# The first group's gate projections as side work of the last stick-breaking units

## The chip, the cores and the metric

The kernel runs on all 8 cores of one Trainium2 chip. Each core does two of the 16 sequences with a full copy of the weights, and no core waits for another. The metric is the device time in microseconds of the slowest core, lower is better. A core has TensorE (PE: matmuls; weight loads are listed as PEld), VectorE (DVE), ScalarE (ACT), GpSimd (POOL) and SyncE (SP). SP and POOL issue the transfers; those of POOL also convert f32 to bf16 on the way.

## The reference, cut to what matters

```python
h = rms_norm(x, ln_mix_pre)
proj = h @ w_in      # -> c_q, c_kv, k_r, sb_qkv, q_m, gate_logits (3 x 1024 columns)
o_mla = causal_softmax_attention(...)     # 8 heads, low-rank q and kv, rotary part
o_sb = stick_breaking_attention(...)      # 8 heads of 64
# z = q k * scale;  log_keep = log_sigmoid(-z) under the strict causal mask
# a = exp(log_sigmoid(z) + reverse exclusive cumsum(log_keep));  o = a v
o_mem = memory_cross_attention(...)       # 4 heads of 128, 256 memory tokens
gates = sigmoid(gate_logits + b_gate)     # 3 gates per channel
merged = sum(gates[i] * (o_i @ w_branch_out[i]) for i in range(3))
x = x + rms_norm(merged @ w_out, ln_mix_post)
h = rms_norm(x, ln_mlp_pre)
x = x + rms_norm(square(relu(h @ w_mlp_up)) @ w_mlp_down, ln_mlp_post)
```

BATCH 16, SEQ 2048, D_MODEL 1024, D_FF 4096, one layer.

## The kernel before, in words

A core's 4096 tokens are eight groups of 512 (`TG`), n = 0 to 7, four to a sequence. Three phases follow one another.

**Attention (`phase_a`).** The work of a group is a list of units (`units_of`): first the stick-breaking units, for four pairs of heads and each block of 128 keys from the last backwards, then four memory units, then the MLA units. Group n has 4(n mod 4)+4 key blocks, so groups 3 and 7 have 64 stick-breaking units, the most. A unit that covers the diagonal has fewer live columns than 512 (128, 256, 384, 512 at the opening of a head pair). On TensorE a stick-breaking unit is two score matmuls (line 453), two value matmuls (487), and four with triangular or constant matrices that form the cumulative sum (513, 517); on ScalarE it is `first_exp` (line 676), `logs` (668) and, once the cumulative sum is in, `last_exp` (656), each over two heads at once; on VectorE the running sum (853, 855). The loop over i runs ahead: TensorE issues scores of unit i+2, values of i and sums of i+1. The scores of i+2 wait for the last exponential of unit i, whose PSUM slot they take.

What is not attention is side work: a generator per engine (`side`, woven in by `Weave`) that goes on by some matmuls after each unit. While group n's units run, the side work is the input projection of group n+1 (`project`: 18 chunks of 128 columns of w_in through `chunk`, line 354, then value rows and small products), and the turning of group n+2's normalized rows. TensorE's share per unit is a quota: `WHOLE` = 228 matmuls over the stick-breaking units, in proportion to the live columns. The projection's results go to two PSUM banks (ring `pj`), and VectorE takes them out. Chunk weights come through four buffers (`wch`) that POOL fills (line 903) in the order of `chunks()`, each load waiting for the matmuls that read its buffer before. For n = 7 there is no side work at all. The normalized, turned rows hT of each group are also stored to a scratch tensor H (`store_rows`), the outputs of the three branches to O (`store`).

**Gates (`phase_c`).** Per group and 128-column block `eb` (8) and branch `br` (3): 8 gate matmuls (line 1115) with `wg[eb]` and hT from H, 4 branch matmuls (1119) with `wb[eb]` and `og` from O, in six PSUM banks taken in turn; ScalarE's sigmoid of the gate (1150) into `gt`; VectorE's product of gate and branch (1186) in place; POOL's two adds per block (1226, 1232) into `merged`. ScalarE may write a set of `gt` (there are two) once the merge two blocks before is done (`s_mg`). In blocks 0 to 3 of group n the output projection of group n-1 (1103) follows; it needs all eight merges. VectorE begins the phase only when the attention's last store is done and the vector `gbc` is loaded (`attention.finished`, then a load of SP). The weights `wg`, `wb` and `wout` are loaded by POOL (1207, 1209, 1211) when the attention's own weights and stores are dead (`weights_dead`), which is at the start of group 7's units: they go where the attention's weights were.

**MLP (`phase_d`).** Up and down matmuls in units of 256 tokens, TensorE-bound to the end.

## Time and profile before

| | us |
|---|---|
| device time, median of 3 runs | 3258.24 |
| lowest of the 3 | 3254.26 |
| profiled execution, device time | 3264.13 |
| profiled execution, span of its slowest core (core 2) | 3262.6 |
| spans of the 8 cores | 3240.5 to 3262.6 |

The span runs from the first to the last instruction of a core; the device time is 1.5 us more. Times in the rows below are in microseconds from the span's start. The granted clock is a share of full speed: 1.00 is 2.4 GHz and 0.50 is 1.2 GHz, a mean over a stretch lies between.

### The profile page before, as it was taken

How to read it: one execution, taken by the hardware profiler on the slowest of the kernel's cores; microseconds unless marked ns; L12 is line 12 of the kernel's file. 1: busy time of each engine (PE TensorE's matmuls, PEld its weight loads, DVE VectorE, ACT ScalarE, POOL GpSimd, SP SyncE). 2: the span in 40 equal slices, each digit the busy share in tenths (PEclk: the TensorE clock that was granted, in tenths of full speed). 3: DMA queues.
4: the chain of work that ended last, by engine and by line, in shares of the span. 5: the costliest groups of instructions: out<-in, count | busy, mean ns of one | idle time of the engine just before them, and what ended most of it. 6: DMA issues, size and time to landing. Idle time of an engine off the chain costs nothing.

```text
span 3262.6 us, 50913 instructions; the slowest of 8 cores (3240.5 to 3262.6 us)
## 1 busy us (share of the span) xinstructions
PE 2892.6 (89%) x16873; PEld 1389.5 (43%) x17136; DVE 1153.4 (35%) x2072; ACT 1768.4 (54%) x2653; POOL 473.9 (15%) x422
## 2 busy tenths in 40 slices
PE   4789888888898878876689999999899999999997
PEld 1333233233233323221124444444466666666665
DVE  2553434224325343411212333333433434343332
ACT  2358798899766779878883232323323333232322
POOL 1101010010010101010002343434410101010101
PEclk9899999999998999977799999999999999999999
DMA  8634254151343915044012232223610101010010
GB/s 160 113 67 89 58 93 66 43 75 30 78 72 85 116 46 78 14 77 72 1 46 84 67 109 85 84 84 130 224 68 27 53 27 53 27 44 35 27 40 27
DMA packets 102279, 226.11 MB, mean 69 GB/s; under 512 B 6800, under 2 KB 42768, under 8 KB 99984
## 3 DMA queue, kind: packets, MB, share of 16 engines
q0 software_dynamic: 49952, 91.73, 17.4%
q1 hardware_dynamic: 52080, 131.11, 11.9%
q8 instruction: 152, 2.49, 0.3%
q14 instruction: 95, 0.78, 0.1%
HBM read 243.23 MB, written 71.30 MB: 96 GB/s over the span
## 4 chain that ended last, share of the span: by engine, by line
PE 73%; ACT 12%; issue 8%; DVE 4%; DMA 3%; POOL 0%; ACTq 0%; POOLq 0%; DVEq 0%; SPq 0%; another core or an unknown queue 0%
PE ps L1394 14%; PE ps L1426 13%; PE ps L1115 10%; PE ps L354 5%; PE ps L1119 5%; PE ps L1103 3%; ACT t_aT L656 3%; PE ps L517 3%; PE ps L513 3%; ACT t_ef L676 3%; PE ps L453 2%; PE ps L497 2%; PE ps L464 2%; PE ps L487 2%; ACT t_scr L668 2%
## 5 line engine op out<-in xcount | busy, mean ns | idle before, releaser
L1394 PE MATMUL ps<-t_h2T,t_wup 128*128 128x256 bf16 x4096 | 523.0, 273 | 0.5 <-ACT t_rl L1447 0.5
L1447 ACT ACTIVATE t_rl<-ps 128x256 bf16<-128x256 f32 x512 | 194.3, 383 | 590.9 <-PE ps L1394 575.2
L1426 PE MATMUL ps<-t_wdn,t_uT 128*128 128x512 bf16 x1936 | 498.6, 379 | 5.9
L1394 PEld LDWEIGHTS ps<-t_h2T,t_wup 128*128 128x128 bf16 x4096 | 399.5, 98 | 138.8 <-issue 0.7
L1510 DVE TENSOR_TENSOR t_uT<-t_rl 128x256 bf16<-128x256 bf16 x512 | 213.4, 424 | 570.6 <-ACT t_rl L1447 538.9
L1115 PE MATMUL ps<-t_hTc,t_wg 128*128 128x512 bf16 x1503 | 359.6, 379 | 1.9 <-issue 0.3
L1150 ACT ACTIVATE t_gt<-ps,t_cols 128x512 f32<-128x512 f32 x192 | 131.7, 687 | 406.5 <-PE ps L1115 406.4
L676 ACT ACTIVATE t_ef<-ps 128x1024 f32<-128x1024 f32 (+2 forms) x320 | 285.8, 893 | 121.2 <-PE ps L457 106.3
L658 ACT ACTIVATE t_aT<-ps 128x1024 bf16<-128x1024 f32 (+1 forms) x352 | 311.0, 903 | 70.9 <-PE ps L471 31.0
L656 ACT ACTIVATE t_aT<-ps 128x1024 bf16<-128x1024 f32 (+2 forms) x320 | 286.6, 896 | 87.3 <-PE ps L517 84.0
L354 PE MATMUL ps<-t_hT,t_wch 128*128 128x512 bf16 (+1 forms) x1180 | 293.0, 383 | 42.5 <-DMA t_wch<-w 20.6
L668 ACT ACTIVATE t_scr<-t_ef 128x1024 bf16<-128x1024 f32 (+2 forms) x320 | 295.8, 925 | 0.0
L855 DVE TENSOR_TENSOR t_scr<-t_scr 128x1024 bf16<-128x1024 bf16 (+3 forms) x256 | 152.1, 594 | 348.0 <-PE ps L517 342.9
L1186 DVE TENSOR_TENSOR t_gt<-ps,t_gt 128x512 f32<-128x512 f32 x192 | 132.1, 690 | 380.1 <-PE ps L1119 346.9
L1426 PEld LDWEIGHTS ps<-t_wdn,t_uT 128*128 128x128 bf16 x2048 | 200.4, 98 | 143.5
L453 PE MATMUL ps<-t_sbq,t_sbk 64*128 64x512 bf16 (+3 forms) x640 | 124.6, 379 | 127.6 <-ACT t_aT L656 121.0
L903 POOL DMA_DIRECT2D t_wch<-w x144 | 76.7, 533 | 1108.3 <-PE ps L354 1052.9
L1115 PEld LDWEIGHTS ps<-t_hTc,t_wg 128*128 128x128 bf16 x1536 | 150.2, 98 | 181.1 <-issue 0.2
L1586 POOL TENSOR_TENSOR t_x<-t_x,t_zc 128x1024 f32<-128x1024 f32 x32 | 89.9, 2829 | 795.5 <-DVE t_zc L1527 795.5
L1119 PE MATMUL ps<-t_og,t_wbr 128*128 128x512 bf16 x755 | 195.3, 379 | 2.6 <-DVE t_gt L1186 1.9
L354 PEld LDWEIGHTS ps<-t_hT,t_wch 128*128 128x128 bf16 x1216 | 118.2, 100 | 184.0 <-issue 69.0
L517 PE MATMUL ps<-t_scr,t_cmat 128*128 128x512 bf16 (+3 forms) x623 | 183.9, 378 | 6.7 <-ACT t_scr L668 5.2
(135 smaller groups left out, 3182.4 us busy)
## 6 DMA issues: line engine op xcount, KB each, us to landing
t_wch<-w POOLq DMA_DIRECT2D x144, 256.0 KB, 4.7
t_rx<-x SPq DMA_DIRECT2D x32, 512.0 KB, 6.5
out<-t_rx SPq DMA_DIRECT2D x32, 512.0 KB, 3.3
t_x<-out SPq DMA_DIRECT2D x16, 1024.0 KB, 5.1
out<-t_x SPq DMA_DIRECT2D x16, 1024.0 KB, 4.0
t_og<-oscr SPq DMA_DIRECT2D x8, 1536.0 KB, 10.5
...
```

Source lines behind the costliest of these rows:

```text
L354: i = e.matmul(ps[:, 6 + slot, 0:ncols], wch[wi % NW][:, k, :], hT[:, k, 0:ncols], start=k == 0, stop=k == 7)
L517: m = e.matmul(ps[:, 2 * slot + i2, c0:TG], c["tneg"], lp[q % 2][:, i2, c0:TG], start=False, stop=True, skip_group_check=True)
L656: e.activation(out=aT[i % 3][:, :, c0:TG], in_=z, func=AF.Exp)._wait_ge(s_cum, sb0[i] + 1).then_inc(s_a, 1)
L658: e.activation(out=aT[i % 3][:, :, c0:TG], in_=z, func=AF.Exp, scale=MSCALE if kind == "mem" else ASCALE)._wait_ge(s_z, i + 1).then_inc(s_ ...
L668: e.activation(out=lp[q % 2][:, :, c0:TG], in_=ef[q % 2][:, :, c0:TG], func=AF.Ln, bias=1.0)._wait_ge(s_e, q + 1).then_inc(s_l, 1)
L676: e.activation(out=ef[q % 2][:, :, c0:TG], in_=ps[:, 2 * (i % 2):2 * (i % 2) + 2, c0:TG], func=AF.Exp)._wait_ge(s_z, i + 1).then_inc(s_e, 1)
L1115: i = e.matmul(ps[:, slot, :], wg[eb][:, br, k, :], hT[n % 2][:, k, :], start=k == 0, stop=k == 7)
L1119: i = e.matmul(ps[:, slot, :], wb[eb][:, br, k, :], og[n % 2][:, br * 4 + k, :], start=k == 0, stop=k == 3)
L1394: m = e.matmul(ps[:, slot, 0:UT], wup[f // 4][:, k, (f % 4) * 128:(f % 4 + 1) * 128], h2T[n % 2][:, k, :], start=k == 0, stop=k == 7)
L1426: m = e.matmul(ps[:, 4 + z, :], uT[j % NU_T][:, tb * 128:(tb + 1) * 128], wdn[f // 4][:, f % 4, half * 512:(half + 1) * 512], start=f == 0 ...
L1447: e.activation(out=rl[i % 3][:], in_=ps[:, slot, 0:UT], func=AF.Relu).then_inc(ub.free[slot], 1)
L1510: e.tensor_tensor(out=uT[i % NU_T][:], in0=rl[i % 3][:], in1=rl[i % 3][:], op=ALU.mult).then_inc(s_u, 1)
```

## The change

The gate projections of group 0 (24 chunks of 8 matmuls) become TensorE's side work of group 7, under a quota of 192 matmuls over its stick-breaking units. SP loads hT of group 0 back from H before that. POOL loads the 24 chunks of gate weights through the four chunk buffers. VectorE copies each result in f32 out of PSUM into `g0[eb]`, which lies where `wg[eb]` will be. In the gates phase group 0 has only branch matmuls; ScalarE takes its sigmoids from `g0`, and POOL issues the load of `wg[eb]` after the merge of each block of group 0, once the three sigmoids have read `g0[eb]`. `wb` and `wout` are loaded when the last chunk's matmuls are done. Group 0's hT is not loaded for the phase. The attention's buffers are laid out anew, so that dead ones lie under `g0` and no live one under `wb`. The diff, with the table of addresses cut:

```diff
--- before.py
+++ after.py
@@ -187,43 +187,46 @@
     NSLOT, NW = 5, 4
 
 
+
-    wch = [at("wch%d" % i, [128, 8, 128], BF16, 2.25 + 2 * i) for i in range(NW)]
-    w1v = at("w1v", [128, 8, 512], BF16, 10.25)
-    hT = at("hT", [128, 8, TG], BF16, 18.25)
-    wuq = at("wuq", [128, 3, 1024], BF16, 26.25)
...
+    wuq = at("wuq", [128, 3, 1024], BF16, 2.25)
+    wch = [at("wch%d" % i, [128, 8, 128], BF16, 8.25 + 9 * i) for i in range(NW)]
...
+    w1v = at("w1v", [128, 8, 512], BF16, 37.25)
+    hT = at("hT", [128, 8, TG], BF16, 74.25)
...
+    g0 = [at("g0_%d" % i, [128, 3, TG], F32, 2.25 + 9 * i) for i in range(8)]
     cq, ckv = cqkv[:, 0:3, :], cqkv[:, 3:5, :]
 
 
@@ -241,7 +244,7 @@
     s_w = [sem(nc, c["sems"], "s_wch%d" % i) for i in range(NW)]
     s_cast = sem(nc, c["sems"], "s_cast")
     s_w1v, s_pos = sem(nc, c["sems"], "s_w1v"), sem(nc, c["sems"], "s_pos")
-    s_hst = sem(nc, c["sems"], "s_hst")
+    s_hst, s_h0 = sem(nc, c["sems"], "s_hst"), sem(nc, c["sems"], "s_h0")
     s_ost = {k: [sem(nc, c["sems"], "s_ost_%s%d" % (k, i)) for i in range(2)] for k in ("sb", "mem", "mla")}
     s_ss, s_ln, s_rstd, s_hn = (sem(nc, c["sems"], n) for n in ("s_ss", "s_ln", "s_rstd", "s_hn"))
     s_rq, s_cq, s_rope, s_cs = (sem(nc, c["sems"], n) for n in ("s_rq", "s_cq", "s_rope", "s_cs"))
@@ -297,6 +300,8 @@
             if n % NG == 0:
                 for j in range(4):
                     yield ("mk", n // NG, j), d["wmk"][j]
+        for j in range(24):
+            yield ("gt", j), d["wg"][j]
 
     WORDER = {key: i for i, (key, _) in enumerate(chunks())}
     VLOADS = {("v", 0): 1, ("mv", 0): 2, ("v", 1): 3, ("v", 2): 3, ("v", 3): 3, ("v", 4): 3, ("mv", 1): 4, ("v", 5): 5,
@@ -435,6 +440,11 @@
                     yield from memory((n + 1) // NG)
             if n + 2 < NQ:
                 yield from turn(("x", n + 2), 4, 2, place(n) + 10)
+            if n == NQ - 1:
+                yield ("mm", 0)
+                e.wait_ge(s_h0, 16)
+                for j in range(24):
+                    yield from chunk(("gt", j), TG)
 
         def scores(i):
             kind, n, hp, kb, c0, opens, closes = U[i]
@@ -539,7 +549,7 @@
                 by_step[i] = complete
                 continue
             if i < after_sb[n]:
-                quota = -(-WHOLE * live(n, i + 1) // live(n, after_sb[n]))
+                quota = -(-(WHOLE if n + 1 < NQ else 192) * live(n, i + 1) // live(n, after_sb[n]))
             else:
                 quota = WHOLE + 4 * (i - after_sb[n] + 1)
 
@@ -839,6 +849,14 @@
                     yield from memory((n + 1) // NG, n)
             if n + 2 < NQ:
                 yield from prepare(n + 2, place(n), n)
+            if n == NQ - 1:
+                for j in range(24):
+                    yield ("fill", pj.at[("gt", j)][1], 0)
+                    if j == 12:
+                        for kind in ("sb", "mem", "mla"):
+                            e.wait_ge(s_ost[kind][(NQ - 2) % 2], 16 * NQ // 2)
+                    slot, z = bank(("gt", j))
+                    e.tensor_copy(out=g0[j // 3][:, j % 3, :], in_=z).then_inc(pj.free[slot], 1)
 
         def added(i):
             _, n, hp, kb, c0, opens, closes = U[i]
@@ -1014,6 +1032,10 @@
                     e.wait_ge(s_ost["mem"][i], 16 * NQ // 2)
                 e.wait_ge(s_ost["mla"][0], 16 * NQ // 2)
                 gates.load(e, 0)
+            if n == NQ - 2:
+                e.wait_ge(pj.full, pj.at[("v", NQ - 1, 3)][1])
+                e.wait_ge(s_hst, 16 * NQ)
+                e.dma_start(out=hT[:], in_=d["H"][0]).then_inc(s_h0, 16)
             if n >= 0:
                 store("mla", n, 0, qn[n % 2])
 
@@ -1037,14 +1059,20 @@
 
     def weights_dead(e):
 
-        slot, _, value = pj.at[("uv", NQ - 1, 3)]
-        e.wait_ge(pj.free[slot], value)
+        e.wait_ge(pj.full, pj.at[("gt", 23)][1])
         e.wait_ge(s_hst, 16 * NQ)
         for kind in ("sb", "mem", "mla"):
             e.wait_ge(s_ost[kind][(NQ - 2) % 2], 16 * NQ // 2)
 
+    def early_gates(e):
+
+        for j in (22, 23):
+            slot, _, value = pj.at[("gt", j)]
+            e.wait_ge(pj.free[slot], value)
+
     a = Phase()
     a.tensor, a.scalar, a.vector, a.gpsimd, a.sync = tensor, scalar, vector, gpsimd, sync
+    a.early_gates, a.g0 = early_gates, g0
     a.finished, a.weights_dead, a.bank_free, a.s_cast = finished, weights_dead, bank_free, s_cast
     return a
 
@@ -1069,7 +1097,9 @@
 
     gb = Ring(nc, c["sems"], "cgb", 6)
     yb = Ring(nc, c["sems"], "cyb", 1)
-    s_wgb = [sem(nc, c["sems"], "s_cw%d" % i) for i in range(8)]
+    s_wg = [sem(nc, c["sems"], "s_cwg%d" % i) for i in range(8)]
+    s_wb = [sem(nc, c["sems"], "s_cwb%d" % i) for i in range(8)]
+    s_g0 = sem(nc, c["sems"], "s_cg0")
     s_wout, s_gbc = sem(nc, c["sems"], "s_cwout"), sem(nc, c["sems"], "s_cgbc")
     s_og = [sem(nc, c["sems"], "s_cog%d" % i) for i in range(2)]
     s_rx = [sem(nc, c["sems"], "s_crx%d" % i) for i in range(2)]
@@ -1105,15 +1135,18 @@
             i.then_inc(yb.full, 1)
 
         for n in range(NQ):
-            e.wait_ge(s_og[n % 2], 32 * (n // 2 + 1))
+            e.wait_ge(s_og[n % 2], 32 * (n // 2 + 1) - 16 * (1 - n % 2))
             for eb in range(8):
                 if n == 0:
-                    e.wait_ge(s_wgb[eb], 32)
+                    e.wait_ge(s_wb[eb], 16)
+                if n == 1:
+                    e.wait_ge(s_wg[eb], 16)
                 for br in range(3):
-                    slot = take_bank(("g", n, eb, br))
-                    for k in range(8):
-                        i = e.matmul(ps[:, slot, :], wg[eb][:, br, k, :], hT[n % 2][:, k, :], start=k == 0, stop=k == 7)
-                    i.then_inc(gb.full, 1)
+                    if n:
+                        slot = take_bank(("g", n, eb, br))
+                        for k in range(8):
+                            i = e.matmul(ps[:, slot, :], wg[eb][:, br, k, :], hT[n % 2][:, k, :], start=k == 0, stop=k == 7)
+                        i.then_inc(gb.full, 1)
                     slot = take_bank(("b", n, eb, br))
                     for k in range(4):
                         i = e.matmul(ps[:, slot, :], wb[eb][:, br, k, :], og[n % 2][:, br * 4 + k, :], start=k == 0,
@@ -1143,12 +1176,18 @@
             for eb in range(8):
                 for br in range(3):
                     cc = C_BG + br * 8 + eb
-                    slot, full, _ = gb.at[("g", n, eb, br)]
-                    e.wait_ge(gb.full, full)
                     if br == 0:
                         wait(e, s_mg, 8 * n + eb - 1)
-                    e.activation(out=gt[eb % 2][br][:], in_=ps[:, slot, :], func=AF.Sigmoid,
-                                 bias=cols[:, cc:cc + 1]).then_inc(gb.free[slot], 1)
+                    if n == 0:
+                        if eb == br == 0:
+                            attention.early_gates(e)
+                        e.activation(out=gt[eb % 2][br][:], in_=attention.g0[eb][:, br, :], func=AF.Sigmoid,
+                                     bias=cols[:, cc:cc + 1]).then_inc(s_g0, 1)
+                    else:
+                        slot, full, _ = gb.at[("g", n, eb, br)]
+                        e.wait_ge(gb.full, full)
+                        e.activation(out=gt[eb % 2][br][:], in_=ps[:, slot, :], func=AF.Sigmoid,
+                                     bias=cols[:, cc:cc + 1]).then_inc(gb.free[slot], 1)
                     if n and br == 1 and 1 <= eb < 5:
                         y_square(n - 1, eb - 1)
                 if n and eb == 4:
@@ -1178,10 +1217,13 @@
         for n in range(NQ):
             for eb in range(8):
                 for br in range(3):
-                    gslot, _, gafter = gb.at[("g", n, eb, br)]
                     slot, full, _ = gb.at[("b", n, eb, br)]
                     e.wait_ge(gb.full, full)
-                    e.wait_ge(gb.free[gslot], gafter)
+                    if n == 0:
+                        e.wait_ge(s_g0, 3 * eb + br + 1)
+                    else:
+                        gslot, _, gafter = gb.at[("g", n, eb, br)]
+                        e.wait_ge(gb.free[gslot], gafter)
                     g_ = gt[eb % 2][br]
                     e.tensor_tensor(out=g_[:], in0=ps[:, slot, :], in1=g_[:], op=ALU.mult).then_inc(gb.free[slot], 1)
                     if n and br == 0 and 1 <= eb < 5:
@@ -1204,10 +1246,8 @@
     def gpsimd(e, mlp):
         attention.weights_dead(e)
         for eb in range(8):
-            e.dma_start(out=wg[eb][:], in_=d["wg"][eb * 3:(eb + 1) * 3].rearrange("c p k m -> p c k m"),
-                        max_dma_last_dim=4096).then_inc(s_wgb[eb], 16)
             e.dma_start(out=wb[eb][:], in_=d["wb"][eb].rearrange("i p k m -> p i k m"),
-                        max_dma_last_dim=4096).then_inc(s_wgb[eb], 16)
+                        max_dma_last_dim=4096).then_inc(s_wb[eb], 16)
         e.dma_start(out=wout[:], in_=d["wout"], max_dma_last_dim=4096).then_inc(s_wout, 16)
 
         def residual(n, tb):
@@ -1230,6 +1270,10 @@
                 if n >= 2 and eb == 0:
                     e.wait_ge(yb.full, yb.at[(n - 2, 3)][1])
                 e.tensor_tensor(out=merged[n % 2][:, eb, :], in0=gts[0][:], in1=gts[2][:], op=ALU.add).then_inc(s_mg, 1)
+                if n == 0:
+                    e.wait_ge(s_g0, 3 * eb + 3)
+                    e.dma_start(out=wg[eb][:], in_=d["wg"][eb * 3:(eb + 1) * 3].rearrange("c p k m -> p c k m"),
+                                max_dma_last_dim=4096).then_inc(s_wg[eb], 16)
                 if n == NQ - 1:
                     e.wait_ge(gb.full, gb.at[("b", n, eb, 2)][1])
                     mlp.load_weights(e, eb)
@@ -1249,7 +1293,8 @@
         b, g = groups[n]
         if n >= 2:
             e.wait_ge(gb.full, gb.at[("b", n - 2, 7, 2)][1])
-        e.dma_start(out=hT[n % 2][:], in_=d["H"][n]).then_inc(s_og[n % 2], 16)
+        if n:
+            e.dma_start(out=hT[n % 2][:], in_=d["H"][n]).then_inc(s_og[n % 2], 16)
         e.dma_start(out=og[n % 2][:], in_=d["O"][b, :, :, g * TG:(g + 1) * TG].rearrange("c p t -> p c t")).then_inc(s_og[n % 2], 16)
 
     def sync(e, mlp):
@@ -1338,8 +1383,8 @@
     rl = [at("rl%d" % i, [128, UT], BF16, 180.25 + 0.5 * i) for i in range(3)]
     uT = [at("uT%d" % i, [128, UT], BF16, 181.75 + 0.5 * i) for i in range(NU_T)]
     junk = at("junkd", [128, 1024], BF16, 192.25)
-    ss, lnv, rstd, ssz, lnz, rsz = (at(name, [128, 2], F32, 206.5 + i / 32) for i, name in enumerate(
-        ("ssd", "lnvd", "rstdd", "ssz", "lnz", "rsz")))
+    ss, lnv, rstd, ssz, lnz, rsz = (at(name, [128, 2], F32, a) for name, a in (
+        ("ssd", 2), ("lnvd", 2.03125), ("rstdd", 2.0625), ("ssz", 2.1875), ("lnz", 2.21875), ("rsz", 0.21875)))
 
     units = [(b, u) for b in range(NBC) for u in range(S // UT)]
     NU = len(units)
```

## Rows read from the trace of the kernel before

**Rows 1.** The cores: span, mean granted TensorE clock.

```profile
core 2: 3262.6 us, clock 0.959
...
core 6: 3244.6 us, clock 0.969
```

**Rows 2.** The page's 40 slices: granted TensorE clock in tenths.

```profile
PEclk9899999999998999977799999999999999999999
```

**Rows 3.** Windows of two stages: length, busy time and count by engine, clock, DMA.

```profile
630.00:819.00 189.00, 154.67 (x762) 58.12 (x776) 68.97 (x122) 176.51 (x206) 14.00 (x24) 0.98 0.34 55
...
1422.00:1640.00 218.00, 142.10 (x544) 41.33 (x553) 41.90 (x78) 173.02 (x197) 12.98 (x17) 0.72 0.35 57
```

**Rows 4.** Groups by line and shape, 1422 to 1640 us.

```profile
L656 ACT ACTIVATE t_aT<-ps 128x1024 bf16<-128x1024 f32 x52 | 53.2, 1023 | 37.0 <-PE ps L517 36.5
```

**Rows 5.** Timeline of ScalarE, group 7: start, length, instruction, wait.

```profile
1422.22 0.38 ACT L676 ACTIVATE t_ef<-ps 128x256 f32<-128x256 f32 x1 [1.22 <-PE ps L457]
...
1433.68 1.02 ACT L656 ACTIVATE t_aT<-ps 128x1024 bf16<-128x1024 f32 x1 [1.00 <-PE ps L517]
...
1437.88 1.02 ACT L656 ACTIVATE t_aT<-ps 128x1024 bf16<-128x1024 f32 x1 [1.33 <-PE ps L517]
...
1635.29 1.02 ACT L656 ACTIVATE t_aT<-ps 128x1024 bf16<-128x1024 f32 x1 [1.14 <-PE ps L517]
...
1640.27 0.60 ACT L647 ACTIVATE t_nrm<-ps 128x512 f32<-128x512 f32 x1 [2.12 <-PE ps L493]
```

**Rows 6.** Timeline of ScalarE, group 3.

```profile
724.33 0.37 ACT L676 ACTIVATE t_ef<-ps 128x256 f32<-128x256 f32 x1
...
768.90 0.37 ACT L676 ACTIVATE t_ef<-ps 128x256 f32<-128x256 f32 x1
```

**Rows 7.** Timeline of all engines, group 3.

```profile
743.61 1.03 PE L354 MATMUL ps<-t_hT,t_wch 128*128 128x512 bf16 x4
743.81 1.02 ACT L656 ACTIVATE t_aT<-ps 128x1024 bf16<-128x1024 f32 x1
...
746.71 1.02 ACT L656 ACTIVATE t_aT<-ps 128x1024 bf16<-128x1024 f32 x1
```

**Rows 8.** Timeline of ScalarE on core 6, group 7.

```profile
1414.71 0.38 ACT L676 ACTIVATE t_ef<-ps 128x256 f32<-128x256 f32 x1 [1.22 <-PE ps L457]
...
1619.85 0.60 ACT L647 ACTIVATE t_nrm<-ps 128x512 f32<-128x512 f32 x1 [1.47 <-PE ps L493]
```

**Rows 9.** Timeline of TensorE, group 0 of the gates phase.

```profile
1720.41 1.67 PE L1115 MATMUL ps<-t_hTc,t_wg 128*128 128x512 bf16 x7 [0.25 <-issue]
...
1722.79 1.89 PE L1115 MATMUL ps<-t_hTc,t_wg 128*128 128x512 bf16 x8
1724.51 1.03 PE L1119 MATMUL ps<-t_og,t_wbr 128*128 128x512 bf16 x4
...
1731.77 1.02 PE L1119 MATMUL ps<-t_og,t_wbr 128*128 128x512 bf16 x4 [1.92 <-DVE t_gt L1186]
...
1784.43 1.89 PE L1115 MATMUL ps<-t_hTc,t_wg 128*128 128x512 bf16 x8
```

**Rows 10.** Timeline of VectorE; the page's group of line 1150.

```profile
1730.93 1.89 DVE L1186 TENSOR_TENSOR t_gt<-ps,t_gt 128x512 f32<-128x512 f32 x3 [8.51 <-ACT t_gt L1150]
...
L1150 ACT ACTIVATE t_gt<-ps,t_cols 128x512 f32<-128x512 f32 x192 | 131.7, 687 | 406.5 <-PE ps L1115 406.4
```

**Rows 11.** Timeline: POOL, gates phase; POOL and VectorE in group 7.

```profile
1732.38 1.26 POOL L1226 TENSOR_TENSOR t_gt<-t_gt,t_gt 128x512 f32<-128x512 f32 x1 [289.06 <-DVE t_gt L1186]
1733.78 1.27 POOL L1232 TENSOR_TENSOR t_merged<-t_gt,t_gt 128x512 bf16<-128x512 f32 x1
...
1437.88 0.76 POOL L1207 DMA_DIRECT2D t_wg<-wg  x1
1438.02 0.69 DVE L855 TENSOR_TENSOR t_scr<-t_scr 128x1024 bf16<-128x1024 bf16 x1 [3.51 <-PE ps L517]
```

**Rows 12.** Window during the loads of the gate and branch weights.

```profile
1440.00:1450.00 10.00, 7.59 (x22) 1.83 (x20) 1.39 (x2) 6.53 (x7) 3.31 (x5) 0.50 1.03 163
```

56 lines of the change are left out of this document (28 added, 28 removed).

## The prediction

> **What bounds the kernel now.** I read the cores' spans first: core 2 is the slowest [rows 1]. Its slices show one long place where TensorE's granted clock is well below full speed: 0.7 in slices 18 to 20, that is 1387 to 1631 us [rows 2]. That is the stick-breaking stage of the last group (group 7), the one group with no side work. The windows of that stage and of the same 64 units of group 3, which carry a projection beside them, show it: 218 us with 142 us of TensorE at a mean clock of 0.72 against 189 us with 154.7 us of TensorE at 0.98 [rows 3]. So the stage with less to do takes longer.
>
> The groups by line tell why: ScalarE does three long activations per unit, and ahead of the last of them (line 656) it sat idle 37.0 us, nearly all of it for the cumulative matmul of line 517 [rows 4]. In time: where the clock is at its low level of 1.2 GHz a full unit takes 4.20 us from one line-656 activation to the next [rows 5]; in group 3, at the full 2.4 GHz and with four side matmuls in the unit, 2.90 us [rows 7], which is ScalarE's own time. TensorE left too idle by ScalarE falls to half clock, and at half clock it is the later of the two.
>
> After the attention comes the gates phase, bound by TensorE: of group 0 it runs 24 times 8 gate and 4 branch matmuls, from 1720.41 to 1784.43 us, with one stall of 1.92 us [rows 9].
>
> **Part 1: 192 matmuls move into the last stick-breaking stage.** The quota spreads them over the stage's 29,696 live columns: 3.3 in a full unit of 512. Three bounds for what the stage (first activation of line 676 to the first of line 647) then takes. Above: group 3's whole stage, 630 to 819 us, 189 us [rows 3]; but there ScalarE also does squares and roots for the projection, which the gates don't have. From ScalarE's side: 218.05 us [rows 5] less the 37.0 us of idle is 181.1 [rows 4]. From group 3's third quarter, which holds none of ScalarE's side work: 724.33 to 768.90, 44.57 us [rows 6]; four of them are 178.3, less the 1.9 us by which the last line-656 activation precedes the quarter's end, plus the tail of 4.98 us from that activation to the first of line 647 [rows 5]: 181.4. This quarter has one wait on a projection's VectorE operations without a counterpart here (some 0.7 us), but the stage's first units may still pass through the low clock as group 3's do. I take 180.5 us: the stage gives back 218.05 - 180.5 = 37.5 us. The range is 178.5 to 189.
>
> What hides the 192 matmuls is ScalarE's 2.90 us per unit. A unit's own eight long matmuls and four side ones fit into it in group 3 [rows 7], and 3.3 are fewer. At the low clock TensorE has nothing to do while the last activation runs, 1.02 us and the handing over [rows 5], some 1.2 us of a 4.20 us unit, and 3.3 side matmuls at twice 0.216 us are 1.4 us: it would be busy without a gap, as group 3 is, whose mean clock is 0.98. What else is issued: 24 evictions in VectorE at 0.69 us, as a product out of PSUM [rows 10] (16.6 us, in a stage in which it is busy 42 of 218 us [rows 3]), placed behind the running sum as group 3's are; 24 chunk loads of 256 KB on POOL's queue, prefetched four deep and used one per 7 us. POOL waits there for nothing that anybody needs: its weight loads behind these (`weights_dead`) now start at the stage's end, near 1602 us, with 5.2 MB for the branch and output weights; at the 163 GB/s of the loads before [rows 12] that is 32 us, with 80 us until they are read. SyncE's load of the first group's hT goes between two stores of group 6, behind a projection matmul that is long done; only the store of group 6's MLA output stands behind it. Cost of all these: 0, at most 2 us.
>
> **Part 2: group 0 of the gates phase.** 192 x 0.216 = 41.5 us of matmuls go from TensorE. Its 96 branch matmuls (24 x 0.864 = 20.7 us) remain, and then something else is late. On the time axis of [rows 9 to 11], on which the phase starts at 1720.41:
> - VectorE starts at 1730.93 whatever the gates do, behind the last store and the load of gbc [rows 10]. TensorE fills its six banks by 1720.4 + 5.2 = 1725.6 and stalls.
> - ScalarE reads the gates from SBUF and has six ready before VectorE starts; then it waits for a free set of gt, which POOL's merge frees.
> - POOL does, per 128-column block, two adds, 1.27 us each and 1.40 us from start to start [rows 11], and now also issues that block's gate-weight load, 0.75 us [rows 11]. With small gaps this is 3.5 us against 2.6 us of TensorE, 2.1 of VectorE and 2.1 of ScalarE (0.69 each [rows 10]). POOL is the bound of group 0: the first merge ends at 1735.05 as now, the k-th 3.5 us later each: the fifth at 1749.05, the eighth at 1759.55.
> - Group 1's first gate matmul needs the bank of the seventh block's first branch: the fifth merge (1749.05), then sigmoid 0.7, product 0.7 and the handing over: 1750.7 instead of 1784.43, 33.7 us earlier.
> - Group 1's first block takes 7.78 us, to 1758.5; then the output projection of group 0 needs the eighth merge, 1759.6: 1.1 us lost. Part 2 gives 32.6 us.
>
> The gate weights, read in group 1, are loaded meanwhile: 0.79 MB at 163 GB/s [rows 12] is 4.8 us each. The first lands near 1743 and is read at 1750.7, the last near 1780 and is read near 1818. Cover 7 us at the tightest; without it the difference is lost. TensorE's stall of 5 us may take its clock down; the 18 branch blocks after it take 15.5 us, at half clock throughout 15.5 us more. POOL's pace leaves some 4.3 us of slack, which one low spell of 7 us (3.5 us lost) doesn't use up. Taken as 0. Bounds of part 2: 41.5 us if nothing replaces the matmuls, 22 us if the clock stays down throughout.
>
> A rule against this part: [rows 11] show a POOL load issue of 0.76 us that a VectorE operation with two SBUF inputs starts into, and neither is lengthened. The Trainium skill (SBUF — State Buffer, "SBUF: two separate sides") says that VectorE and GpSimd share a port pair under an exclusive lock, so that GpSimd can't write a load's descriptors while VectorE holds it. By that rule issue and operation would follow one another; the trace doesn't bear it out here. If it held for the products of this phase, it would be rival 3.
>
> **Sum.** 3264.13 - 37.5 - 32.6 = 3194.0 us. The profiled execution was 5.9 us over the median of 3258.24. Core 2's stage was long: the eight cores' stages last from 205.1 (core 6, [rows 8]) to 218.05. But what decides after the change is the span less this stage, and that is 3044.6 us on core 2 and 3039.5 us on core 6 [rows 1, 8]: core 2 is late there too, as some core will be in each execution. So I put the median after at 3194 as well, a gain of 64 us on the median. Two per cent, about what a measurement of this kernel can tell from no change, is 65.2 us: 3193.1. My forecast lies at that border.
>
> **Rivals.**
> 1. POOL's issue of a load runs beside its adds: block 2.7 us, the eighth merge at 1754, group 1 at about 1746.5. For: POOL has nothing but order between them. Against: in attention issues follow each other at 0.76 us. Time 3188. Chance 0.14.
> 2. The clock falls at the openings of the head pairs, where there are fewer live columns and so fewer side matmuls (192 where group 3 has 228), or in group 0 a second time. For: TensorE is less busy than in group 3. Against: group 3's mean of 0.98. Two to five spells of two to three units, 0.8 to 1.3 us each: plus 6. Time 3200. Chance 0.12.
> 3. POOL's load issue waits for VectorE's product each time: 7 x 0.69 = 4.8 us more until the eighth merge. Time 3199. Chance 0.04.
> 4. The side matmuls don't lift the clock, but hide: 52 full units at 4.2 us [rows 5] and 12 shorter ones at some 2.8 are 252 us for the stage, 34 more instead of 37.5 less. Against: [rows 3, 7]. Time 3264.1 + 34 - 32.6 = 3266. Chance 0.02.
> 5. Slower: the clock stays low as in rival 4, and the side matmuls stand in the unit's chain, because the next scores queue behind them and ScalarE waits for these. Then 192 x 0.43 = 82 us come on top of the 252, and only 32.6 us come back: 3348. It makes the kernel slower as soon as the stage loses over 32.6 us. Against: at the low clock TensorE's idle time lies just where the side matmuls go, and group 3 has more of them. Chance 0.02.
>
> **How the numbers follow.** My case has 0.66 (3194, its own range 3188 to 3201), split by the border: 0.36 faster by over 2%, 0.30 within. With rival 1 faster is 0.50; within is 0.30 + 0.12 + 0.04 + 0.02 = 0.48; slower 0.02. The range takes part 1 at best (178.5) with part 2 at 36 for the low end, 3188, less 3 us of the cores' chance: 3185; for the high end group 3's stage of 189 with part 2 at 30: 3205.
>
> **What would show it.** In the changed profile: the stage at about 180.5 us with the granted clock near 1.00 and full units at 2.90; line 656 with under 5 us of idle; TensorE stalled some 5 us after the attention's end plus 5; merges in group 0 3.5 us apart with a load issue between them; group 1's first gate matmul 30 us after the phase's start; the cores' spans closer together. Units of over 3.5 us in the stage, merges under 3 us apart, or a wait of group 1's gates for their weights would make it wrong.

## The result, and the profile after

Four executions of the changed kernel took 3219.11, 3196.26, 3196.42 and 3216.21 us: median 3206.32, against 3257.26 for the kernel before beside it. The ratio is 0.9844, with a 95% interval of [0.9803, 0.9885]: the same by the 2% line, but a gain in truth, since the interval stays clear of 1. The forecast of 3194 lay 12 us low, and its range ended at 3205, 1.3 us short. The profiled execution is the long one, 3219.11 us. (Executions in which all cores of a die ran long at a low clock are left out everywhere; either kernel has them, and in the longest, 3691.6 us with the kernel before, four cores had a mean clock of 0.80 to 0.81.)

The cores' spans come first, as in [rows 1]:

```profile
core 0: 3214.5 us, clock 0.970
core 1: 3217.6 us, clock 0.966
core 2: 3185.1 us, clock 0.979
core 3: 3191.6 us, clock 0.977
core 4: 3180.8 us, clock 0.981
core 5: 3189.1 us, clock 0.978
core 6: 3180.9 us, clock 0.981
core 7: 3196.9 us, clock 0.973
```

Six cores are at 3181 to 3197, where they were forecast; cores 0 and 1 stand 18 to 21 us above the next, at the lowest clocks. In the other long execution it is the same two cores; in the two of 3196 us no core is longer than 3195. So there are two questions: did the steps go as forecast on the six cores, and what happened on the two?

**The stage.** The window of the last stick-breaking stage on core 2 (us, then busy us and count of TensorE, its weight loads, VectorE, ScalarE, POOL; granted clock, DMA share, GB/s), and two of its groups by line and shape:

```profile
1410.00:1593.00 183.00, 149.97 (x750) 55.20 (x748) 56.29 (x102) 172.66 (x198) 10.61 (x20) 0.98 0.22 34
```

```profile
L666 ACT ACTIVATE t_aT<-ps 128x1024 bf16<-128x1024 f32 x52 | 53.3, 1025 | 4.9 <-PE ps L527 4.0
...
L359 PE MATMUL ps<-t_hT,t_wch 128*128 128x512 bf16 x192 | 52.4, 382 | 0.0
...
L859 DVE COPY t_g<-ps 128x512 f32<-128x512 f32 x23 | 15.7, 684 | 0.5
```

Against [rows 3] and [rows 4]: 183 us in place of 218, the clock 0.98 in place of 0.72, and ScalarE's idle time ahead of its last activation 4.9 us in place of 37.0 (this is line 666 now, 656 before), though 192 matmuls and their evictions were added. ScalarE is busy 172.66 us, as before (173.02): it is the bound now. From the first activation of line 686 (1410.55) to the first of line 657 that ends the stage (1592.81) core 2 needs 182.3 us; all eight cores need 182.2 to 182.4, where they needed 205.1 to 218.05.

**Group 0 of the gates phase.** TensorE's timeline on core 2 (start, length, instruction, wait), the counterpart of [rows 9]:

```profile
1672.42 5.34 PE L1152 MATMUL ps<-t_og,t_wbr 128*128 128x512 bf16 x24
1684.74 14.68 PE L1152 MATMUL ps<-t_og,t_wbr 128*128 128x512 bf16 x60 [6.98 <-DVE t_gt L1228]
1700.41 2.75 PE L1152 MATMUL ps<-t_og,t_wbr 128*128 128x512 bf16 x12 [0.99 <-DVE t_gt L1228]
1703.85 1.89 PE L1148 MATMUL ps<-t_hTc,t_wg 128*128 128x512 bf16 x8 [0.70 <-DVE t_gt L1228]
...
1712.57 3.61 PE L1133 MATMUL ps<-t_wout,t_merged 128*128 128x512 bf16 x16 [0.79 <-POOL t_merged L1272]
```

Six banks are filled in 5.3 us, TensorE stalls 7 us, and the first gate matmul of group 1 comes 31.4 us after the phase's start (on the eight cores 30.8 to 34.3; before it was 64.0, on the eight cores 64.0 to 68.0). POOL's timeline on core 2 says who sets that pace:

```profile
1685.34 1.26 POOL L1266 TENSOR_TENSOR t_gt<-t_gt,t_gt 128x512 f32<-128x512 f32 x1 [84.12 <-DVE t_gt L1228]
1686.75 1.27 POOL L1272 TENSOR_TENSOR t_merged<-t_gt,t_gt 128x512 bf16<-128x512 f32 x1
1687.96 0.78 POOL L1275 DMA_DIRECT2D t_wg<-wg  x1
1688.76 1.30 POOL L1266 TENSOR_TENSOR t_gt<-t_gt,t_gt 128x512 f32<-128x512 f32 x1
1690.20 1.27 POOL L1272 TENSOR_TENSOR t_merged<-t_gt,t_gt 128x512 bf16<-128x512 f32 x1
```

Two adds and a load issue in series, 3.45 us from merge to merge.

Core 2's whole account: 3262.6 - 3185.1 = 77.5 us. The stage gave 35.8, group 0 of the gates 32.6 (64.02 to 31.43), the rest of the attention 0.5; what comes after group 1's start takes 3.1 more (1481.3 against 1478.2), and the remaining 11.7 came before the stage began (1410.55 against 1422.22), in work that the change doesn't touch: core 2 happened to be the latest in the execution of before.

**What is on cores 0 and 1.** TensorE's timeline of core 1:

```profile
1679.60 5.34 PE L1152 MATMUL ps<-t_og,t_wbr 128*128 128x512 bf16 x24
1693.03 21.04 PE L1152 MATMUL ps<-t_og,t_wbr 128*128 128x512 bf16 x72 [8.09 <-DVE t_gt L1228]
1713.90 2.27 PE L1148 MATMUL ps<-t_hTc,t_wg 128*128 128x512 bf16 x8
```

Windows of core 0, on which TensorE went on at 1689.98 after a stall of 7.2 us:

```profile
1686.40:1693.20 6.80, 3.22 (x8) 1.17 (x9) 3.68 (x6) 0.00 (x0) 2.47 (x2) 0.50 1.02 336
1693.30:1699.30 6.00, 5.95 (x28) 2.71 (x28) 3.59 (x6) 3.89 (x6) 5.67 (x6) 1.00 0.97 184
1699.50:1859.70 160.20, 159.01 (x598) 66.06 (x609) 47.22 (x61) 43.35 (x67) 59.19 (x45) 0.81 0.43 101
1860.00:1900.00 40.00, 39.79 (x183) 18.18 (x186) 17.77 (x20) 13.64 (x20) 23.70 (x14) 1.00 0.30 93
```

On core 2, near the end of that stretch:

```profile
1850.00:1860.00 10.00, 10.00 (x49) 4.52 (x47) 3.85 (x6) 2.75 (x4) 8.21 (x5) 1.00 0.37 118
```

On core 0 the granted clock falls to 0.50 at the stall, comes back to 1.00 for 6 us, and then goes to 0.81, which is neither of the two levels, for 160 us. On core 1 it is back at 1.00 for less than 1 us (from 1698.7) and goes to 0.81 at 1699.6, within 0.2 us of core 0, 6.5 us after TensorE's restart; it ends there at 1860.0. Eight gate matmuls take 2.27 us instead of 1.89, and a gate with its branch 3.15 instead of 2.59. From group 1's start to the end cores 1 and 0 need 1503.7 and 1505.4 us, the others 1479 to 1481: 22 to 26 us. An upper estimate from the windows agrees: some 146 us of group 1 and after at 0.81 on core 1 lose 146 x 0.19 = 28 us. The Trainium skill (TensorE: Matmul & The Clock Gate, Part 1) tells of a current limiter that takes a whole die to 13/16 of the clock once three of its cores run dense matmuls, for as long as the load lasts. The value fits 0.81; the extent doesn't fit, since here two cores of four show it, for some 160 us, while all eight run dense matmuls during and after it.

The median of 3206.32 is the mean of 3196.42 and 3216.21, one execution without the spell and one with it. Without the spell the changed kernel takes 3196 us, 2 us over the forecast.

### The profile page after: what moved, and what is told of

Same layout as the page of the kernel before. It is cut to its first block, busy times and chain, and to the rows that moved or that the text cites. A ratio compares the mean times of both kernels' runs of the same rounds, so it can differ in the third digit from the quotient of the medians.

```text
span 3217.6 us, 51296 instructions; the slowest of 8 cores (3180.8 to 3217.6 us)
## 1 busy us (share of the span) xinstructions
PE 2908.7 (90%) x17136; PEld 1392.4 (43%) x17136; DVE 1166.8 (36%) x2096; ACT 1767.6 (55%) x2653; POOL 486.1 (15%) x446
## 4 chain that ended last, share of the span: by engine, by line
PE 73%; ACT 13%; issue 8%; DVE 4%; DMA 2%; POOL 0%; ACTq 0%; POOLq 0%; DVEq 0%; SPq 0%
PE ps L1439 14%; PE ps L1471 14%; PE ps L1148 9%; PE ps L359 6%; PE ps L1152 5%; PE ps L1133 4%; ACT t_ef L686 4%; PE ps L507 2%; ACT t_scr L678 2%; PE ps L474 2%; ACT t_aT L666 2%; PE ps L523 2%; PE ps L527 2%; PE ps L463 2%; ACT t_aT L668 2%
## 5 line engine op out<-in xcount | busy, mean ns | idle before, releaser
L1492 ACT ACTIVATE t_rl<-ps 128x256 bf16<-128x256 f32 x512 | 194.7, 384 | 590.3 <-PE ps L1439 573.5
L1471 PE MATMUL ps<-t_wdn,t_uT 128*128 128x512 bf16 x2048 | 517.1, 379 | 0.0
L359 PE MATMUL ps<-t_hT,t_wch 128*128 128x512 bf16 (+1 forms) x1408 | 355.9, 387 | 33.2 <-DMA t_wch<-w 14.3
L1148 PE MATMUL ps<-t_hTc,t_wg 128*128 128x512 bf16 x1344 | 331.3, 391 | 0.0
L1189 ACT ACTIVATE t_gt<-ps,t_cols 128x512 f32<-128x512 f32 x168 | 115.3, 687 | 386.0 <-PE ps L1148 384.4
L359 PEld LDWEIGHTS ps<-t_hT,t_wch 128*128 128x128 bf16 x1408 | 137.9, 100 | 201.2 <-issue 66.0
L1152 PE MATMUL ps<-t_og,t_wbr 128*128 128x512 bf16 x768 | 206.0, 398 | 8.2 <-DVE t_gt L1228 8.1
L1148 PEld LDWEIGHTS ps<-t_hTc,t_wg 128*128 128x128 bf16 x1344 | 134.7, 100 | 168.9 <-issue 44.3
L527 PE MATMUL ps<-t_scr,t_cmat 128*128 128x512 bf16 (+3 forms) x640 | 175.1, 356 | 5.2 <-ACT t_scr L678 5.2
```

Source lines behind the costliest of these rows:

```text
L359: i = e.matmul(ps[:, 6 + slot, 0:ncols], wch[wi % NW][:, k, :], hT[:, k, 0:ncols], start=k == 0, stop=k == 7)
L527: m = e.matmul(ps[:, 2 * slot + i2, c0:TG], c["tneg"], lp[q % 2][:, i2, c0:TG], start=False, stop=True, skip_group_check=True)
L1148: i = e.matmul(ps[:, slot, :], wg[eb][:, br, k, :], hT[n % 2][:, k, :], start=k == 0, stop=k == 7)
L1152: i = e.matmul(ps[:, slot, :], wb[eb][:, br, k, :], og[n % 2][:, br * 4 + k, :], start=k == 0, stop=k == 3)
L1471: m = e.matmul(ps[:, 4 + z, :], uT[j % NU_T][:, tb * 128:(tb + 1) * 128], wdn[f // 4][:, f % 4, half * 512:(half + 1) * 512], start=f == 0 ...
L1492: e.activation(out=rl[i % 3][:], in_=ps[:, slot, 0:UT], func=AF.Relu).then_inc(ub.free[slot], 1)
```

## The experiments

After the trace I held: the mechanism is as forecast (POOL sets the pace of group 0), and the excess is the 0.81 spell. Theory A: TensorE's stall and restart bring the spell. Theory B: the changed kernel's denser work brings it, stall or none. Theory C: it is a state that comes by chance, or goes with the chip, and that either kernel meets.

### The changed kernel again, on four chips

No edit.

> The changed kernel once more, to see how its executions spread. Of its four so far two took 3196 us and two 3216 to 3219 us, the latter with cores 0 and 1 at 3212 to 3218 us, which in the one with a trace had a granted clock of 0.81 for 160 us from the gates phase on. Theory A (the idle stretch of TensorE of 7 to 8 us at the start of the gates phase, with the dense work after it, brings this spell on) and theory B (the spell belongs to the changed kernel's denser work as a whole) both expect two kinds of executions again, near 3196 and near 3217, on cores 0 and 1. Theory C (a chance state of this chip's cores that any kernel meets) expects it also in the runs of the kernel before, 20 us over its median on cores 0 and 1.

3197.8, 3197.5, 3200.3 and 3196.7 us; ratio 0.9817 [0.9802, 0.9831]. Stage 182.3 to 182.4 us, group 1 at 30.6 to 34.1 us after the phase's start. No spell, in the times or in the trace. Three more such runs, each on another chip:

> The changed kernel a third time, for the spread of its executions beside further ones of the kernel before. Undisturbed 3195 to 3200 us, 0.982 of the kernel before. Theory C (the 0.81 spell on two cores of a die is a state that either kernel meets; the kernel before had it in two executions of the last comparison, at 3271 and 3290 us): if it comes, it comes on some pair of cores and not always on cores 0 and 1, and the kernel before has it as well. Theory A' (the changed kernel has its own short form of it, on cores 0 and 1 after the start of the gates phase): again about half of its executions at 3215 to 3220 us with cores 0 and 1 ahead.

3215.1, 3191.9, 3219.8, 3213.2, 3217.7: ratio 0.9869 [0.9839, 0.9900]. Four of five have it, on cores 4 and 5, on 6 and 7 (twice), and on 0, 1, 6 and 7. Windows of core 4 in the profiled execution (3215.1), on which TensorE went on at 1689.39:

```profile
1685.00:1692.00 7.00, 2.61 (x7) 0.99 (x8) 3.45 (x6) 0.00 (x0) 1.86 (x2) 0.52 0.94 259
1692.10:1695.30 3.20, 3.20 (x17) 1.43 (x15) 1.85 (x4) 1.95 (x3) 3.04 (x4) 1.00 1.14 345
1695.50:1857.60 162.10, 162.10 (x619) 67.17 (x618) 49.02 (x63) 44.62 (x69) 62.41 (x48) 0.81 0.46 104
```

Again it is some 160 us long, and again it begins when the clock has already been back at 1.00, here 6 us after TensorE's restart.

> Control: the changed kernel, beside the three that follow on the same chip. If this chip has the short 0.81 spell at all: some executions at 3213 to 3220 us with one or two pairs of cores (0 and 1, 4 and 5, 6 and 7) 22 us longer than the rest; else all near 3196.

3190.3, 3192.4, 3195.5, 3195.5; 0.9808 [0.9793, 0.9823]. None of the long kind.

> Control again: the last one showed no execution of the changed kernel with the short spell, so the three beside it said nothing on fill and gap except that the version without a gap had one (3209 us, cores 2 and 3). If this chip has it: executions at 3213 to 3220 us.

3196.2, 3197.3, 3194.8; 0.9801 [0.9763, 0.9840]. None of the long kind. On these three chips together 11 executions lie between 3190 and 3200. Of the other nine (five on a fourth chip, and the first four, whose chip is not on record) 3 do, and 6 have the long spell.

But the traces of the last two runs hold short spells of the same value. Core 2 in the run of 3190.3, then core 2 in that of 3196.2:

```profile
1700.00:1715.00 15.00, 14.91 (x58) 6.13 (x57) 7.52 (x12) 7.50 (x12) 14.32 (x14) 0.81 1.04 194
...
1704.00:1718.00 14.00, 14.00 (x55) 5.68 (x53) 7.53 (x12) 7.40 (x12) 13.04 (x13) 0.81 1.07 181
```

Each is 15 us long and on cores 2 and 3 (the first run has one of 4 us on cores 6 and 7 as well), and costs at most 15 x 0.19 = 3 us, which the times do not show. So 0.81 came on at least three chips; what differs is how long it stayed.

### The stall put into the kernel before

```diff
             e.wait_ge(s_og[n % 2], 32 * (n // 2 + 1))
+            if n == 0:
+                e.wait_ge(s_gbc, 16)
```

In the kernel before TensorE now waits for `gbc` ahead of its first gate matmul.

> The kernel before with one wait more: TensorE waits for gbc ahead of the gates phase's first matmul, so that it stands idle there some 9 us and then goes on densely. It has nothing of the change. 3257 + 9 - 2 = 3264 us in undisturbed executions (the 2 us of its stall on VectorE go). Theory A: some executions with 0.81 on cores 0 and 1 after this point, 3285 us. Theory B and C: no more of them than in the kernel before.

> The kernel before with TensorE waiting some 5 to 9 us for gbc at the start of the gates phase, again. Theory A: executions near 3287 us with a pair of cores 22 us longer, where the control has its own. Theory B: none beyond what the kernel before has.

> The kernel before with the gap alone. Theory A: some near 3287 us on a pair of cores, if the control has its own; theory B: none beyond those of the kernel before.

Ratios 1.0018 [1.0006, 1.0030], 1.0013 [0.9988, 1.0038], 1.0016 [1.0006, 1.0026], each with a median of 3264 to 3266: the wait itself costs some 5 us and nothing more. In the three traces TensorE stood still for 10.2 to 12.7 us and its clock was at 0.50 for 10 to 14 us, then at 1.00. In none of the executions did a pair of cores stand 22 us above the rest, and no trace has a stretch at 0.81. The stall and restart alone, in a kernel that otherwise does the old work, don't bring the spell on these three chips; but the changed kernel had no long one on them either, so this speaks against A only weakly.

### The stall filled with matmuls nobody reads

```diff
+                    if n == 0 and eb == 2 and br == 0:
+                        attention.bank_free(e, 6)
+                        for k in range(40):
+                            e.matmul(ps[:, 6, :], c["ones"], og[0][:, k % 12, :], start=True, stop=True)
```

The changed kernel plus 40 extra matmuls between the sixth and the seventh branch block of group 0.

> The changed kernel with the idle stretch filled: after the first six branch results TensorE does 40 matmuls of 512 columns into a bank that nobody reads (8.6 us at 2.4 GHz), then goes on as it did. VectorE, ScalarE and POOL are as in the changed kernel. Undisturbed executions 3196 to 3197 us. Theory A: no execution with 0.81 on cores 0 and 1; the clock stays at 1.00 through the start of the phase. Theory B: as many as in the changed kernel.

> The changed kernel with the 8 us gap of TensorE filled by 40 matmuls, again. Theory A (the gap, in which the clock falls to its lower level, and the return to dense work bring the spell on): no execution at 3213 to 3220 us where the control has them; all undisturbed ones at 3194 to 3200. Theory B (the dense work and loads of this phase bring it on, gap or none): as many as the control.

> Theory A (the gap brings the spell on): none at 3213 to 3220 us, where the control has some. Theory B (the phase's dense work, gap or none): as many as the control.

TensorE's timeline and window on core 2, first run:

```profile
1674.56 5.34 PE L1156 MATMUL ps<-t_og,t_wbr 128*128 128x512 bf16 x24
1679.73 8.80 PE L1153 MATMUL ps<-t_og,t_cmat 128*128 128x512 bf16 x40
1688.37 13.27 PE L1156 MATMUL ps<-t_og,t_wbr 128*128 128x512 bf16 x60
```

```profile
1680.00:1690.00 10.00, 10.00 (x48) 4.52 (x47) 3.68 (x6) 1.05 (x2) 2.29 (x2) 1.00 0.86 276
```

The clock stays at 1.00 through the place of the stall, and group 1 starts 31.2 to 33.0 us after the phase's start (30.9 to 33.0 in the three runs), no earlier than without the filling. Times 3194.3 and 3199.8; 3193.2, 3195.2, 3191.2 and 3204.3; 3196.8, 3195.3, 3204.0 and 3203.2; ratios 0.9813, 0.9816 and 0.9813, each within 0.0012 of the unfilled one of the same chip. So what the stall does to the clock at once (0.50 for some 7 to 10 us on all cores) costs nothing: it lies in POOL's slack, as forecast. About the spell these runs say little: their three traces have no stretch at 0.81, where two of the three beside them have a short one. Whether filling the stall prevents it on a chip that shows it was not tried.

### Part 1 alone: how many matmuls lift the clock

```diff
+            if n == NQ - 1:
+                yield ("mm", 0)
+                evicted(("uv", n, 2))
+                evicted(("uv", n, 3))
+                for j in range(192):
+                    yield ("mm", 0)
+                    e.matmul(ps[:, 6 + j // 8 % 2, :], sbk[1][:, j % 4, 0:128], sbk[2][:, j % 4, :], start=j % 8 == 0, stop=j % 8 == 7)
...
-                quota = -(-WHOLE * live(n, i + 1) // live(n, after_sb[n]))
+                quota = -(-(WHOLE if n + 1 < NQ else 193) * live(n, i + 1) // live(n, after_sb[n]))
```

The kernel before, with 192 matmuls in the last stage whose results nobody reads, without evictions and loads; then with 96 and with 48.

> Part 1 alone: the kernel before, with 192 matmuls of 512 columns as side work of group 7's stick-breaking units under the changed kernel's quota, on data that lies there, into the two side banks, read by nobody; no chunk loads, no evictions, the gates phase untouched. It does 41 us of matmuls more than the kernel before. Theory A (TensorE left too idle loses its clock, and filling it gives the clock back): the stage takes 182 us on every core instead of 205 to 218, and the kernel 3257 - 29 = 3228 us. Rival B (the stage is shorter for another reason: the weights' loads no longer run through it): the stage stays at 205 to 218 us or grows, 3257 us or more.

> As before it, with 96 matmuls instead of 192: 1.65 in a full unit. If the clock needs only a little more work than the stage has, the stage is again 182 us and the kernel 3228 us; if it needs what group 3 has, the clock goes on swinging between its two levels and the stage takes some 195 to 205 us, the kernel 3240 to 3250 us. No theory here fixes which; the first is taken.

> Part 1 alone with 48 matmuls instead of 192, 0.8 in a full unit. With 192 the stage took 182.4 us, with 96 it took 184.1 on most cores and 190.1 on one, with none 205 to 218. If the clock depends on how busy TensorE is, this one lies between: the stage 188 to 200 us, uneven over the cores, the kernel 3235 to 3248 us. Rival: any work at all in the gaps is enough, and the stage stays near 184 us, the kernel at 3230 us.

| side matmuls | stage on the eight cores, us | times, us |
|---|---|---|
| 0 (before) | 205.1 to 218.05 | beside 96 and 192: 3248 to 3262, and 3271 and 3290; beside 48: 3249 to 3258 |
| 48 | 189.5 to 198.7 | 3245.4, 3241.0 |
| 96 | 184.1 to 190.1 | 3227.4 to 3231.7, ratio 0.9908 [0.9874, 0.9943] |
| 192 | 182.4 to 182.7 | 3223.8 to 3228.5, ratio 0.9895 [0.9848, 0.9942] |

Added work alone makes the stage 23 to 36 us shorter, and the clock in it is 0.98 (core 5, 1413 to 1595 us) where it was 0.72: the gain of part 1 is the clock, and not what the matmuls compute. In the changed kernel the stage is 182.2 to 182.4 us, so evictions, loads and SyncE's earlier transfers cost it nothing. It takes no full load: with 48 the typical core's stage is 194.7 us, with 96 it is 184.2 (182 was expected), and with 192 it is 182.4. On the time of the kernel part 1 is worth 31 us here (3225.6 against 3256.2, the medians), and part 2 the other 30 or so (to 3196).

### Group 0's products started earlier

```diff
         def y_copy(n, tb):
...
+            if n == 0 and tb == 0:
+                attention.finished(e)
...
         def y_norm(n, tb):
...
+            if n == 0 and tb == 0:
+                e.wait_ge(s_gbc, 16)
...
-        e.wait_ge(s_gbc, 16)
-        attention.finished(e)
```

The changed kernel, with VectorE's two waits moved from ahead of the products to where their data is first used, so that the stall of 7 us goes.

> The changed kernel with VectorE's two waits of the gates phase put where they are needed: for gbc ahead of the first normalization, for the attention's stores ahead of the first copy of y. Group 0 then starts when its first branch matmul is done, some 8 us sooner, and TensorE has no idle stretch of 7 us. By the term for POOL (3.45 us per block) group 1's first gate matmul comes 23 to 24 us after the phase's start instead of 31. All theories: an undisturbed execution takes 3196 - 8 = 3188 us. Theory A: no execution with cores 0 and 1 20 us longer. Theory B: as many as in the changed kernel.

A miss: 3207.1, 3211.1 and 3211.9 us, ratio 0.9853 [0.9837, 0.9870], slower than the changed kernel by some 13 us, where 3188 was expected. TensorE's timeline, and a DMA issue between 1690 and 1700 us (KB, us to landing), core 2:

```profile
1702.88 2.75 PE L1152 MATMUL ps<-t_og,t_wbr 128*128 128x512 bf16 x12 [0.98 <-DVE t_gt L1230]
1724.82 3.57 PE L1148 MATMUL ps<-t_hTc,t_wg 128*128 128x512 bf16 x8 [19.18 <-DMA t_og<-oscr]
```

```profile
t_og<-oscr SPq DMA_DIRECT2D x1, 1536.0 KB, 33.8
```

Group 0 did run ahead, but group 1 then waited 19.2 us for its attention output. The DMA issues of the changed kernel, core 2, 1660 to 1680 us, show what that load takes there:

```profile
t_og<-oscr SPq DMA_DIRECT2D x1, 1536.0 KB, 10.7
```

There it is issued at 1679.30, 6.9 us after the phase's start, and has landed at 1690.0, when POOL's first gate-weight load (1687.96, above) has just been issued. In this experiment it is issued at 1690.68 and the first weight load at 1690.45, so it shares the DMA engines with one weight load after another and lands at 1724.5. TensorE goes on at 1724.82. That this sharing is the cause is what the next run tests.

### The loads of group 1 ahead, then POOL's issues batched

```diff
                 gates.load(e, 0)
+                gates.load_og(e, 1)
+                e.wait_ge(s_av, NU)
+                gates.load_h(e, 1)
```

The previous kernel with group 1's two loads issued before the phase. The next takes that one and moves POOL's weight issues:

```diff
-                if n == 0:
-                    e.wait_ge(s_g0, 3 * eb + 3)
+                if n == 0 and eb in (1, 3, 7):
+                    for q in {1: (0,), 3: (1,), 7: (2, 3, 4, 5, 6, 7)}[eb]:
+                        e.wait_ge(s_g0, 3 * q + 3)
```

> VectorE's waits put where they are needed, as in the run that began group 0 early and then stood 19 us for group 1's og; and now group 1's og is loaded behind group 0's, and its hT as soon as the last MLA unit is done, both ahead of the gate weights. Theory A (that wait was the operands of group 1 sharing the DMA engines with the gate weights' loads): group 1's first gate matmul comes 23 to 25 us after the phase's start, undisturbed executions take 3197 - 8 = 3189 us. Rival B (the gate weights themselves come too late when group 0 is shorter): TensorE waits for wg of block 0 or 1, and the time is 3197 us or more.

> As the one before, and POOL issues only two gate-weight loads between group 0's merges (after the second and the fourth), the other six after the eighth. Theory A (POOL's two adds and one load issue, 3.45 us per block, bound group 0): merges come 2.7 us apart where no load is issued, group 1 starts after 20 to 21 us, 3186 us. Rival B (ScalarE, VectorE and POOL wait for one another around two sets of gt, and this ring is the bound): blocks stay at 3.2 to 3.5 us and the time at that of the run before, 3189 us; or the six late loads hold up group 1, over 3192 us.

> The version with no gap of TensorE at all (VectorE's waits moved, group 1's operands loaded ahead, gate-weight loads in a batch). Theory A: undisturbed executions at 3180 to 3187 us, none 22 us over that. Theory B: some at 3203 to 3210 us, as many as the control has.

> Theory A: none 22 us over 3183 us. Theory B, which its execution at 3209 us speaks for: as many as the control.

With the loads ahead: 3186.9, 3185.0, 3183.1; 0.9768 [0.9721, 0.9814]; group 1 starts 23.3 to 23.5 us after the phase's start, and the wait of 19 us is gone. With the batch too: 3179.5, 3186.8, 3183.1, ratio 0.9762 [0.9715, 0.9809], and group 1 at 21.4 to 21.6. POOL's timeline, core 3:

```profile
1699.11 1.27 POOL L1277 TENSOR_TENSOR t_merged<-t_gt,t_gt 128x512 bf16<-128x512 f32 x1
1700.34 1.28 POOL L1271 TENSOR_TENSOR t_gt<-t_gt,t_gt 128x512 f32<-128x512 f32 x1
1701.76 1.27 POOL L1277 TENSOR_TENSOR t_merged<-t_gt,t_gt 128x512 bf16<-128x512 f32 x1
...
1705.61 4.63 POOL L1281 DMA_DIRECT2D t_wg<-wg  x6
```

```profile
1677.88 20.92 PE L1155 MATMUL ps<-t_og,t_wbr 128*128 128x512 bf16 x96
```

Merges are 2.65 us apart where no issue lies between them, and TensorE's 96 branch matmuls run without a gap (20.92 us, 2.6 us a block, so it is as late as POOL now). The times of these two versions overlap; only group 1's start tells them apart. On a second chip this version took 3179.9, 3185.5, 3180.1 and once 3208.8 us (0.9802 [0.9762, 0.9843]), on a third 3190.0, 3186.8, 3183.0 and 3181.1 (0.9768 [0.9741, 0.9795]). It is the best version here, with the one before it: 11 to 14 us below the changed kernel without the spell, 73 to 75 us below the kernel before. The execution of 3208.8 had cores 2 and 3 at 3207 and 3204 us and the clock of the die's four cores at 0.968 to 0.972: by its size the spell, though no trace of it was kept. The trace of that chip's run of 3179.9 shows what this one leaves open. Windows of its core 0:

```profile
1670.00:1687.00 17.00, 16.93 (x106) 7.19 (x103) 7.45 (x12) 13.17 (x19) 6.33 (x6) 1.00 0.37 108
...
1687.30:1702.40 15.10, 15.10 (x59) 6.23 (x58) 9.59 (x15) 8.91 (x14) 14.22 (x13) 0.81 0.95 165
1703.00:1710.00 7.00, 7.00 (x34) 3.11 (x32) 1.39 (x2) 1.37 (x2) 6.83 (x9) 1.00 0.95 239
```

Cores 0 and 1 have 15 us at 0.81, with TensorE busy and its clock at 1.00 up to that moment and no stall ahead of it. So a spell comes without stall and restart, and theory A falls, as far as it makes them necessary.

## Why the prediction came out as it did

- **Stage.** Forecast 180.5 us, measured 182.2 to 182.4 on all cores; 37.5 us forecast to come back, 35.8 on core 2. Mechanism (clock up, ScalarE's 2.90 us per unit the bound) and bounds right. The quarters begin at 1410.55, 1455.67, 1499.53 and 1543.39: the two in the middle are 43.9 us, 0.7 less than group 3's, as expected; the first is 45.1. The end was mis-sized: the last activation of line 666 starts 45.1 us into its quarter (1588.48), where 42.7 stood in the sum, and the tail after it is 4.3 instead of 5.0.
- **Added evictions, chunk loads, moved loads: 0.** Borne out, since the stage is as long with them as without (182.2 to 182.4 and 182.4 to 182.7).
- **Rivals 4 and 5**, a clock not lifted and side work in the unit's chain: fell; the stage is short.
- **POOL's pace.** Forecast 3.5 us a block, measured 3.45; group 1 forecast after 30.3 us, measured 30.8 to 34.3 (31.4 on core 2); at the output projection 1.1 us forecast, 0.79 measured. Up to group 1's start part 2 gave 32.6 us on core 2, where the working had 33.7, and what comes after took 3.1 us more, where it had 1.1: 29.5 in all, for 32.6. In the median of the eight cores group 0 is 34.5 us shorter (66.4 to 31.9), and what comes after is 2.1 us longer on the six undisturbed ones. Taking the issues out from between the adds (2.65 us a block) brings group 1 forward, so POOL is the bound that was named. Rival 1 (issue beside the adds) fell. (Its 1746.5 for group 1 should read 1747.5 by its own 2.7 us a block.) Rival 3 fell as well: no issue waited for a product. On core 2 the first seven issues fall between two triples of products, so they test no overlap; the eighth overlaps a product by 0.28 us and takes 0.78 us as the others do, the product its 0.69. The Trainium skill (SBUF — State Buffer, "SBUF: two separate sides") ties the lock to a VectorE operation in a 2-port perf mode "or with two SBUF inputs (only against a GpSimd op that reads SBUF)". The products here read one operand from PSUM, and the GpSimd instruction, here as in the prediction's row, is a load issue (`t_wg<-wg`) that reads no SBUF tile, so neither decides on that rule.
- **The loads' cover.** Gate weights never late, as forecast: the first load on core 2 landed 8.4 us after its issue, at 1696.4, 7.5 us before it was read (forecast 7). The working left out the loads on SyncE's queue that share the DMA engines with them. In the changed kernel this cost nothing: group 1's attention output had landed 14 us before it was read (1690.0 and 1703.85), two us after the first weight load was issued. It is the place where the next improvement failed.
- **The median.** 3194 from two arguments: core 2's sum, and that another core would be late in its place. Three chips gave 3190 to 3200 (0.980 to 0.982), so the number held there, but in part by luck. On core 2 the steps gave 35.8, 29.5 and 0.5, that is 65.8 us of the forecast 70.1; it still ended at 3185.1, below the 3192.5 of the sum, since it happened to reach the stage 11.7 us earlier. That another core would be late in its place held: in the two executions of 3196 us it was core 3 once and core 5 once.
- **The step that failed** is the term for TensorE's clock from group 0 of the gates on: "TensorE's stall of 5 us may take its clock down ... Taken as 0", with rival 2 (plus 6 us) as its only alternative. For the low level in the stall 0 is right. But a third granted value, 0.81, stood for 160 us afterwards, in group 1 and beyond, where TensorE has no slack: 22 to 26 us on a pair of cores, in 2 of the 4 executions of the result. That makes 3206.3 out of 3196. The range had no room for it. Nothing in [rows 2] or [rows 3] shows such a spell, and no core in the trace of the kernel before has one. Three executions of that kernel had late cores of their own (3271, 3285 and 3290 us; in the first a pair, cores 2 and 3, 14 us above the rest), of which no trace was kept.

What brings the spell stays open. It is not the restart: it begins 6 to 15 us after it, with the clock back at 1.00, and in the version without a stall as well. Whether a stall makes it last is not settled: the two traced spells of 160 us both had one ahead of them. How far it goes with the chip is open: the changed kernel had a long one in four of five executions on one chip and in none of 11 on three others, but short ones on two of these three. One thing is common to the five traces that have it: each spell begins while the gate weights are being loaded beside dense matmuls, 2 to 12 us after the first of these loads was issued. They are five of the 13 traces of kernels that load these weights in group 0; none of the seven traces of kernels that load them during the attention has one. That speaks for theory B, with these loads as part of the work, but no run changed the loads alone on a chip that shows long spells, and the late pair of the kernel before speaks for C. Neither is shown.
